# One sequence for the top-k rounds of the last two tiles, spread over the scan and the level passes

### What is the reference?

```python
# recurrence, per chunk of 64 (b = cumsum of the log gates)
att = einsum('bhtk,bhsk,bhtsk->bhts', qc, kc, exp(b_t - b_s))    # causal
o = einsum(qc * exp(b), s) + att @ vc
s_new = exp(b_last) * s + (kc * exp(b_last - b)).T @ vc
# attention: the top-k of the index scores pick the keys of each query
score = einsum('bqhk,bqh->bqk', relu(q_i @ k_i.T / 8), w_i)
score = where(admissible, score, NEG_BIG)
_, top_idx = top_k(score, 128)           # 48 for the sample rows
p = softmax(where(valid, q @ k[top_idx] / sqrt(128), NEG_BIG))
merged = concat(o_normed_and_gated, p @ v[top_idx]) @ w_out
```

### What does the change do?

The 32 rounds of tiles 3 and 4, with the mask of each, become one sequence that is drawn from in order: 3 rounds before the scan, 8 right behind it, two in each of the first five level passes and one in each of the other eleven passes. None is left for the places behind the level passes. GpSimd's low part of unit 16 (AG) moves from ahead of the wait for the scan to behind the differences of the first level.

```diff
--- before.py
+++ after.py
@@ -564,10 +564,12 @@
             g.memset(att, 0.0).then_inc(s["pool_zeroed"], 1)
             pool.dma_start(states_hi[:, 2], d["state"]).then_inc(s["state_in"], 16)
 
-            for n in range(AQ + 2, AG + 1):
-                in_low(n)
+            in_low(AQ + 2)
+            in_low(AQ + 3)
             pool.wait_ge(s["scan_done"], 1)
             for n, (kind, hp, h) in enumerate(DECAYS):
+                if n == 1:
+                    in_low(AG)
                 for u in range(AG + 1, IN_UNITS):
                     if n == LOW_AT[u - AG - 1]:
                         in_low(u)
@@ -1871,8 +1873,18 @@
             v.scalar_tensor_tensor(gate_b, zf, 0.0, gate_a, ALU.min, ALU.subtract).then_inc(s["gate_min"], 1)
             top_rounds(2, TOP_ROUNDS // 2)
             top_mask(2)
-            top_rounds(3, TOP3_BEFORE)
-
+            late = [0]
+
+            def late_rounds(n):
+
+                for _ in range(n):
+                    t = 3 + late[0] // TOP_ROUNDS
+                    top_round(t)
+                    late[0] += 1
+                    if late[0] % TOP_ROUNDS == 0:
+                        top_mask(t)
+
+            late_rounds(LATE_BEFORE_SCAN)
             dve.wait_ge(s["gate_diff"], 1)
             dve.wait_ge(s["gate_min"], 2)
             for h in range(HEADS):
@@ -1883,6 +1895,7 @@
                     last = v.tensor_tensor_scan(zf[:, h, lo:lo + w], ones[:, 0:w], zf[:, h, lo:lo + w], 0.0, ALU.mult,
                                                 ALU.add)
             last.then_inc(s["scan_done"], 1)
+            late_rounds(LATE_AFTER_SCAN)
 
             def query_scales():
 
@@ -1937,6 +1950,7 @@
                 if kind == "diag":
                     lv += 1
                     collect(lv - 2)
+                    late_rounds(1)
                     continue
                 dve.wait_ge(s["dexp_done"], nd + 1)
                 e, gd = decay[:, nd % 2], decayed[:, lv % 2]
@@ -1958,11 +1972,7 @@
                         query_scales()
                     if lv == 3:
                         key_norm()
-                    if 4 <= lv < LAST_TOP3:
-                        top_round(3)
-                    if lv == LAST_TOP3:
-                        top_mask(3)
-                        top_rounds(4, TOP4_IN_LEVELS)
+                    late_rounds(2 if lv <= len(VALUE_AT) else 1)
                 else:
                     if kind == "k" and hp == 0:
                         dve.wait_ge(s["level_mm"], len(LEVEL_PASSES))
@@ -1974,9 +1984,9 @@
                         v.tensor_tensor(k2, k2, e, ALU.mult).then_inc(s["mult_done"], 1)
                 nd += 1
 
+            late_rounds(2 * TOP_ROUNDS - late[0])
             for n in range(3):
                 rope_head(n)
-            top_rounds(4, TOP4_BEFORE_STATES)
             dve.wait_ge(s["elast_done"], 1)
             dve.wait_ge(s["state_in"], 16)
             dve.wait_ge(s["out_sem"], 16 * 4)
@@ -1998,8 +2008,6 @@
 
             for n in range(3, 5):
                 rope_head(n)
-            top_rounds(4, TOP_ROUNDS - TOP4_BEFORE_STATES - TOP4_IN_LEVELS)
-            top_mask(4)
 
             dve.wait_ge(s["oroot_done"], 1)
             dve.wait_ge(s["ag_done"], 1)
@@ -2792,9 +2800,7 @@
 LOW_AT = 2, 9, 10
 GATE_AT = 8, 9, 11, 13
 TOP_ROUNDS = TOPK // 8
-TOP3_BEFORE = 7
-LAST_TOP3 = 4 + 1 + TOP_ROUNDS - TOP3_BEFORE
-TOP4_BEFORE_STATES, TOP4_IN_LEVELS = 4, 4
+LATE_BEFORE_SCAN, LATE_AFTER_SCAN = 3, 8
 
 
 def unit_bank(n):
```

### Where does the old version spend its time?

One profiled execution on the slowest core, in us unless ns is written; L12 is line 12 of the kernel. 1 busy time (PEld: TensorE's weight loads), 2 busy tenths in 40 slices (PEclk: granted clock), 3 DMA queues, 4 the chain that ended last, 5 costly groups with the idle time before them and its releaser, 6 DMA issues. The chain is left out here.

```text
span 2035.8 us, 36676 instructions
## 1 busy us (share of the span) xinstructions
PE 1911.7 (94%) x14367; PEld 1452.1 (71%) x14367; DVE 1363.1 (67%) x2140; ACT 1195.2 (59%) x1466; POOL 815.9 (40%) x508
## 2 busy tenths in 40 slices
PE   4899999999998879999999997999999989999999
PEld 2677777776767746667777775777777666777777
DVE  7767873467948863577786348778763687778632
ACT  5677776645733343377787335777753337777631
POOL 6666611021544001376660024776400368666000
PEclk9999999998999888999999999999999989999999
DMA  3232336521201021022323221232332012233330
GB/s 143 83 103 83 103 146 230 189 68 51 68 32 42 17 83 42 1 83 103 104 83 115 86 70 63 103 103 89 113 113 96 26 44 99 88 106 109 115 104 30
DMA packets 28017, 179.75 MB, mean 88 GB/s; under 512 B 3472, under 2 KB 3952, under 8 KB 12288
## 3 DMA queue, kind: packets, MB, share of 16 engines
q1 hardware_dynamic: 22896, 161.08, 22.7%
q0 software_dynamic: 5008, 17.14, 2.3%
HBM read 174.38 MB, written 3.83 MB: 88 GB/s over the span
## 5 line engine op out<-in xcount | busy, mean ns | idle before, releaser
L2196 PE MATMUL ps<-big 128*128 128x296 f16 (+1 forms) x2464 | 716.1, 291 | 28.1 <-DVE big L1409 8.6
L2200 PE MATMUL ps<-big 128*128 128x296 f16 (+1 forms) x2464 | 716.0, 291 | 21.7 <-DVE big L1299 13.1
L2197 PE MATMUL ps<-big 128*128 128x296 f16 (+1 forms) x2464 | 715.9, 291 | 0.0
L2178 PE MATMUL ps<-big 128*128 128x296 f16 (+1 forms) x4296 | 550.6, 290 | 5.8 <-DVE big L1417 3.2
L2178 PEld LDWEIGHTS ps<-big 128*128 128x128 f16 x4296 | 417.0, 98 | 131.6 <-DVE big L1417 4.4
L457 POOL TENSOR_TENSOR big<-big 128x512 f32<-128x512 f32 x88 | 119.1, 1354 | 574.2 <-ACT big L713 335.5
L2196 PEld LDWEIGHTS ps<-big 128*128 128x128 f16 x2464 | 242.4, 98 | 107.5 <-ACT ps L758 13.5
L2200 PEld LDWEIGHTS ps<-big 128*128 128x128 f16 x2464 | 242.4, 98 | 97.5 <-DVE big L1299 18.3
L2197 PEld LDWEIGHTS ps<-big 128*128 128x128 f16 x2464 | 242.5, 98 | 66.2 <-issue 0.8
L1409 DVE SCALAR_TENSOR_TENSOR big<-big,scales 128x2048 f16<-128x2048 f32 x88 | 250.0, 2842 | 7.6 <-ACT big L732 6.8
L1404 DVE SCALAR_TENSOR_TENSOR big<-big,scales 128x1536 f16<-128x1536 f32 x88 | 202.8, 2304 | 74.5 <-ACT big L724 74.4
(11 more groups left out here) (327 smaller groups left out, 2568.4 us busy)
## 6 DMA issues: line engine op xcount, KB each, us to landing
big<-in_w_up SPq DMA_DIRECT2D x88, 1024.0 KB, 4.7
big<-in_w_dn SPq DMA_DIRECT2D x32, 1408.0 KB, 5.9
big<-in_w_in POOLq DMA_DIRECT2D x20, 512.0 KB, 6.0
big<-in_w_in SPq DMA_DIRECT2D x20, 512.0 KB, 3.5
big<-in_w_out SPq DMA_DIRECT2D x1, 4096.0 KB, 12.0
resid<-in_x SPq DMA_DIRECT2D x4, 592.0 KB, 6.6
out_y<-resid SPq DMA_DIRECT2D x8, 296.0 KB, 4.9
big<-in_w_ai SPq DMA_DIRECT2D x1, 2048.0 KB, 11.8
```

Of the source, the lines that this page charges most:

```text
L2178: last = mm(ps[:, bank + hf, 0:n], w, x[:, hf * HALF:hf * HALF + n], start=start, stop=stop)
L2196: mm(out, w[:, 0, c], xop[:, 0, x, c, 0:FFN_COLS[f]], start=start, stop=False, skip_group_check=True)
L2197: mm(out, w[:, 1, c], xop[:, 0, x, c, 0:FFN_COLS[f]], start=False, stop=False, skip_group_check=True)
L2200: last = mm(out, w[:, 0, c], xop[:, 1, x, c, 0:FFN_COLS[f]], start=False, stop=(c == DC // 2 - 1), skip_group_check=True)
```

### How fast was the old version?

| | |
|---|---|
| median of 3 runs | 2037.12 us |
| profiled execution, its own time | 2037.59 us |
| profiled execution, span | 2035.8 us |
| TensorE busy | 1911.7 us (94%) |
| VectorE busy | 1363.1 us (67%) |
| ScalarE busy | 1195.2 us (59%) |
| GpSimd busy | 815.9 us (40%) |
| granted TensorE clock, mean | 0.977 |

### Did it help?

Run time stayed within half a per cent, down by 0.19%.

Over 20 runs each, the changed kernel takes 2035.07 us (2031.82 to 2037.82) and the kernel before 2039.38 us (2034.52 to 2046.11). The ratio is 0.9981, with a 95% interval of 0.9974 to 0.9987: 0.19% faster, about 3.9 us (the two medians lie 4.31 us apart). The effect is real; the interval holds 0.2%, so the runs do not say on which side of 0.2% it lies. The three runs of before known at the forecast lay lower (2037.12 us) than the 20.

The account below looks back on a forecast made before the run. TensorE was taken to set the pace in the level passes, and VectorE's order of work behind them. Two waits saved 5.4 + 2.3 us, less 2.4 us for extra rounds: 5.3 us saved, predicting 2032.0 us, range 2028.5 to 2035.5.

Parts of the forecast that it names:

- a gain of 5.3 us: Whole kernel: two shorter TensorE waits save 5.4 and 2.3 us, extra rounds in level passes cost 2.4 us.
- VectorE's order sets the time: Behind the level passes, where TensorE is busy from 585 to 650 us, the order of VectorE's work is the time.
- 5.4 us of this wait: TensorE's 7.96 us wait before 661.28: one round is left of VectorE's 7.0 us mask and four rounds; 5.4 us go.
- the 2.33 us wait for the recurrent states: TensorE's wait before 690.41, held up by four VectorE rounds: it goes whole, 2.3 us saved.
- the earlier scan buys nothing: Scan ends about 6 us earlier without gain: ScalarE's projections still to evacuate keep the first exponential where it was.
- the eight rounds behind the scan fit into the idle there: Behind the scan: eight rounds, 12.3 us, fit into the 16.9 us that VectorE idles there.
- the eight removed from the end were hidden: Eight rounds at the end cost nothing before: VectorE waited another 1.02 us after them.
- VectorE's sixth product, by 1.7 us: Early level passes: sixth product comes about 1.7 us after TensorE wants it, mid the two passes starting at 607.98.
- Rounds in later passes cost some 0.7 us more: Level passes after the sixth product's delay: rounds there cost some 0.7 us more.
- a cost of 2.4 us in all: Level passes: total forecast cost of the moved rounds, from the 1.7 us late sixth product and 0.7 us in later passes.
- A gain of over 0.2%: Whole kernel: faster by over 0.2% at chance 0.63; within 0.2% had 0.30, slower by over 0.2% had 0.07.

### Why the forecast had the mechanism right and the gain too large

The forecast was a gain of 5.3 us. Measured is 0.19%, about 3.9 us. Two single traces show 3.88 us of it in one local stretch, from TensorE's first value product to VectorE's reciprocal for the recurrence's output norm: 142.07 us before, 138.19 us after.

The main cause of the measured 0.19% is one wait of TensorE. Ahead of its last two level passes it stood idle for 7.96 us while VectorE did a mask and four top-k rounds; with one round there it stands 2.54 us. With three rounds put back there from behind the scan, the wait was 7.15 us and the kernel was level with the one before (ratio 1.0001), against 0.9981 for the change. It is not the only one needed: two waits gave 5.4 and 2.5 us and the moved rounds cost 4.2; with either of the two waits put back the kernel measured level with the one before.

- That VectorE's order sets the time behind the passes in which TensorE is busy throughout, from 650 us on, and that 5.4 us of this wait would go: right. It was 5.42.
- That the 2.33 us wait for the recurrent states would go whole: right. The part of the stretch that holds it is 2.50 us shorter. With the last four rounds and the mask of tile 4 put there, ahead of the states, the wait was 3.92 us and the ratio 0.9998 (0.9989 to 1.0008).
- That the earlier scan buys nothing: right. Counted back from the first value product it ended 4.6 us earlier, not 6. The scan's move and GpSimd's alone, in the kernel before, left the local stretch at 142.15 us against 142.07, since ScalarE's last evacuation and table load set the start.
- That the eight rounds behind the scan fit into the idle there, and that the eight removed from the end were hidden: right. VectorE still idles 9.29 us at the first place, and now 17.04 us at the second, and from TensorE's column sums to the reciprocal it is 8.60 us in both kernels.
- That the double rounds in the first five level passes make TensorE wait for VectorE's sixth product, by 1.7 us: right in place, 1.32 us measured. With one round in every pass and thirteen behind the scan the wait was gone.
- "Rounds in later passes cost some 0.7 us more", and so a cost of 2.4 us in all: this is the step that failed. The two terms were 1.7 and 0.7. Up to the wait ahead of the last two passes the rounds cost 1.51 us, less than forecast. But the sequence ends with a round and a mask in the last diagonal pass, and those stand between TensorE's last level pass and VectorE's key products, where there was no slack: VectorE's products of the keys with their last decays followed TensorE's last pass at 0.1 us before and at 1.88 us now. That is 1.72 us on the path which the forecast, having called the wait VectorE's own, did not follow beyond it. With this round and mask moved behind the last rotation, the local stretch fell by 2.08 us and the ratio to 0.9971 (0.9960 to 0.9983). Another 1.00 us went between the key products and the states, where TensorE did its transposes and exchanges at 1.2 GHz for longer; no term of the forecast stood for it. The cost was 1.51 + 1.72 + 1.00 = 4.2 us, not 2.4.

So the sum was 5.42 + 2.50 + 0.19 - 4.23 = 3.9 us, and not 5.3 (the 0.19 us came between the exchange behind the states and the column sums). The time of 2035.07 us lies in the range of 2028.5 to 2035.5, near its upper end. Part of that is the base: the forecast started from the median of three runs, 2037.12 us, and 20 runs gave 2039.38. A gain of over 0.2% had been given 63%, and 0.19% came out, with an interval of 0.13% to 0.26% that leaves the side open.

The 1.00 us goes with the schedule, as far as one trace of each of seven kernels shows. From the key products to the first state product it took 14.2 to 14.5 us in the three kernels that have a round and the mask ahead of the key products, 13.5 to 13.7 us in the three that have neither there, and 13.2 us in the one with the round alone. In the first three TensorE waited 3.6 to 3.7 us before its transposes of the keys, and the first eight records of these took 1.97 us at a granted clock of 0.50; in the next three it waited 1.8 us, and they took 1.09 us at 1.00. When the round and the mask left their place, 0.84 of the 1.00 us came back.

What one wait does to the clock is less settled. Behind 2.53 to 2.54 us of idle the last two passes took 6.04 us in three traces, with a clock of 0.71 over 660 to 665 us in the changed kernel, and 4.42 us at 1.00 in a fourth, with one round in every pass and thirteen behind the scan. By the Trainium skill (TensorE: Matmul & The Clock Gate, "What's actually happening") the throttled clock is the default, activity releases it, and the monitor is free-running. These four traces, in which one length of wait met both clocks, agree with that; whether the fourth has the higher clock by its schedule or by chance is not settled, as no kernel was profiled more than once.

### What carries over to other kernels?

When a filler is taken out of a wait, follow the chain to the next place where the same engine is awaited: a filler left at the end of a sequence can stand on the path there, as one round and its mask did here: they cost 1.7 us, beside a net gain of 3.9 us. Independent work is best placed where its engine waits for something that it cannot hasten (16.9 us behind the scan here), and only then in passes with a few us of slack each. Compare local stretches of two traces as well as run times when a change is worth a few us and single runs spread over more.

### What did the runs show of the hardware?

A wait of TensorE can cost more than its length: after 3.92 us of idle an exchange (two fp32 products of 296 columns, four records) took 2.34 us at a granted clock of 0.50, where it takes 1.16 us at 1.00, as at 688.45 us of the changed kernel. In all seven traces the first exchange behind the transposes of the keys, after 2.8 to 3.7 us of idle, took 2.34 us at 0.50, and the transposes met 1.00 behind 1.8 us of idle, a mean of 0.80 behind 2.7 us and 0.50 behind 3.6 us or more. Waits of 2.53 to 2.54 us met either clock.

A top-k round of 528 columns takes VectorE 1.53 to 1.54 us with 128 rows as with 80: the rounds that start at 655.95 (80 rows) in the changed kernel and at 597.08 (128 rows) in the kernel before are of the same length, so the small last tile is as dear as the others.
